# Up-projections as one narrow and one 512-column pass, with the high and low parts of the tokens side by side

## The diff under test

The high and low parts of the tokens become one tensor xhl, so that `xhl[:, kt, :, :]` is 512 columns: high and low. For each tile, the low weights are multiplied with the high tokens (8 matmuls of 256 columns, into the bank's first half), and the high weights with high and low tokens at once (8 matmuls of 512 columns, into the whole bank). A bank now holds one tile, in two halves that must be added: ScalarE copies the second halves of two banks to SBUF, and VectorE adds the first halves. The up slabs of the plain stages alternate between banks 0, 1 and 2, 3; the gate slab always has banks 0, 1 and the value slab 2, 3. The gated stages take the convolution from the SBUF copy, and their splits stand elsewhere in the order. ReLU moves from ScalarE into VectorE's squaring. Up slabs outside the four feed-forward stages still use the old function.

```diff
-        xh = sb("xh", [P, KT, T], F32R)
-        xl = sb("xl", [P, KT, T], F32R)
+        xhl = sb("xhl", [P, KT, 2, T], F32R)
+        pall = ctx.enter_context(nc.psum_tensor("ps", [P, 8, CH], F32))
+        ps = [pall[:, i, :] for i in range(8)]
+        xh, xl = xhl[:, :, 0, :], xhl[:, :, 1, :]
+        def halves(b):
+            return [pall[:, b:b + 2, k * T:(k + 1) * T] for k in range(2)]
...
 # ScalarE, plain stage
-                    nc.scalar.activation(r[:, g % 2, :], ps[g % 2][:, :], ACT.Relu).then_inc(bank_free, 1)
+                    nc.scalar.activation(r[:, g % 2].rearrange("p (a t) -> p a t", t=T), halves(2 * (g % 2))[1], ACT.Copy).then_inc(up_low, 1)
...
 # ScalarE, gated stage
                 def group(g, i=None):
                     up = s0 + 3 * g - 1 if g else s0
+                    act.wait_ge(slab_used, at(i, 12, up + 1))
                     if g:
-                        split(up + LOOKAHEAD, i, 12)
-                    act.wait_ge(slab_used, at(i, 12, up + 1))
-                    mid(2 * (g % 2), cg[:, g % 2], 2 * g, i)
-                    split(up + 1 + LOOKAHEAD if g else up + LOOKAHEAD, i, 12)
-                    act.wait_ge(bank_free, at(i, 8, stage.f0 + 4 + 2 * g + 1))
+                        act.wait_ge(conv_tap, at(i, 16, 2 * (cbase + 2 * g - 1)))
+                    nc.scalar.activation(u[:, 0], halves(0)[1], ACT.Copy).then_inc(up_low, 1)
+                    mid(0, cg[:, g % 2], 2 * g, 2 * g, i)
+                    split(up + LOOKAHEAD, i, 12)
+                    act.wait_ge(conv_tap, at(i, 16, 2 * (cbase + 2 * g + 1)))
                     nc.scalar.activation(sg[:, g % 2, :], ..., ACT.Silu).then_inc(gate_act, 1)
                     act.wait_ge(slab_used, at(i, 12, up + 2))
-                    mid(2 * (g % 2) + 1, cv[:, g % 2], FT2 + 2 * g, i)
-                    if g < CV_GROUPS - 1:
-                        split(up + 2 + LOOKAHEAD if g else up + 1 + LOOKAHEAD, i, 12)
+                    if g:
+                        act.wait_ge(conv_tap, at(i, 16, 2 * (cbase + 2 * g)))
+                    nc.scalar.activation(u[:, 1], halves(2)[1], ACT.Copy).then_inc(up_low, 1)
+                    mid(1, cv[:, g % 2], FT2 + 2 * g, 2 * g + 1, i)
+                    split(up + 1 + LOOKAHEAD, i, 12)
                     act.wait_ge(hid_sq, at(i, 4, base + g + 1))
                     nc.scalar.activation(hh[:, g % 2, :, :]..., h[:, g % 2, :], ACT.Copy).then_inc(hid_hi, 1)
+                    if 0 < g < CV_GROUPS - 1:
+                        split(up + 2 + LOOKAHEAD, i, 12)
...
 # VectorE, plain stage
+                    dve.wait_ge(up_low, at(i, TURN // 2, lbase + g + 1))
+                    nc.vector.tensor_tensor(r2, halves(2 * (g % 2))[0], r2, ALU.add).then_inc(bank_free, 1)
-                    nc.vector.tensor_tensor(h[:, g % 2, :], r[:, g % 2, :], r[:, g % 2, :], ALU.mult).then_inc(hid_sq, 1)
+                    nc.vector.scalar_tensor_tensor(h[:, g % 2, :], r[:, g % 2, :], 0.0, r[:, g % 2, :], ALU.max, ALU.mult).then_inc(hid_sq, 1)
...
 # VectorE, gated stage
+                def sums(part, e, i):
+                    dve.wait_ge(up_low, at(i, 8, lbase + e + 1))
+                    nc.vector.tensor_tensor(u[:, part], halves(2 * part)[0], u[:, part], ALU.add).then_inc(bank_free, 1)
...
                 def group(g, i=None):
                     up = s0 + 3 * g - 1 if g else s0
-                    if g:
-                        split(up + LOOKAHEAD, i, 12)
-                    taps(2 * (g % 2), cg[:, g % 2], 2 * g, 2 * g, i)
-                    split(up + 1 + LOOKAHEAD if g else up + LOOKAHEAD, i, 12)
-                    taps(2 * (g % 2) + 1, cv[:, g % 2], FT2 + 2 * g, 2 * g + 1, i)
+                    sums(0, 2 * g, i)
+                    taps(0, cg[:, g % 2], 2 * g, 2 * g, i)
+                    split(up + LOOKAHEAD, i, 12)
+                    sums(1, 2 * g + 1, i)
+                    taps(1, cv[:, g % 2], FT2 + 2 * g, 2 * g + 1, i)
                     dve.wait_ge(gate_act, at(i, 4, CV_GROUPS * l + g + 1))
...
                     nc.vector.tensor_tensor(h[:, g % 2, :], sg[:, g % 2, :], cv[:, g % 2]..., ALU.mult).then_inc(hid_sq, 1)
-                    if g < CV_GROUPS - 1:
-                        split(up + 2 + LOOKAHEAD if g else up + 1 + LOOKAHEAD, i, 12)
+                    split(up + 1 + LOOKAHEAD, i, 12)
                     dve.wait_ge(hid_hi, at(i, 4, base + g + 1))
                     nc.vector.tensor_tensor(hl[:, g % 2, :, :]..., h[:, g % 2, :], hh..., ALU.subtract).then_inc(hid_lo, 1)
+                    if 0 < g < CV_GROUPS - 1:
+                        split(up + 2 + LOOKAHEAD, i, 12)
...
 # TensorE
+            def slab_wide(s, bank, i=None, step=0, stage=None):
+                slab(s, i, step)
+                wa, wb = pair(s, T)
+                if stage:
+                    pe.wait_ge(bank_free, stage.f0 + 2)
+                for a in range(2):
+                    if stage and a:
+                        pe.wait_ge(bank_free, stage.f0 + 3)
+                    for kt in range(KT):
+                        if stage and a == 0 and kt % 4 == 0:
+                            pe.wait_ge(xh_done, 4 * stage.prep + 3 + kt // 4)
+                        nc.tensor.matmul(ps[bank + a][:, 0:T], wb[:, kt, a * P:(a + 1) * P], xh[:, kt, :], start=(kt == 0), stop=False,
+                                         skip_group_check=True)
+                for a in range(2):
+                    for kt in range(KT):
+                        if stage and a == 0 and kt % 4 == 0:
+                            pe.wait_ge(bank_free, stage.f0 + 3 + kt // 4)
+                        ins = nc.tensor.matmul(ps[bank + a], wa[:, kt, a * P:(a + 1) * P], xhl[:, kt, :, :], start=False, stop=(kt == KT - 1),
+                                               skip_group_check=True)
+                ins.then_inc(slab_used, 1)
...
-                    slab_up(s0 + 2 * g - 1 if g else s0, g % 2, i=i, step=TURN, stage=None if g else stage)
+                    slab_wide(s0 + 2 * g - 1 if g else s0, 2 * (g % 2), i=i, step=TURN, stage=None if g else stage)
...
-                        pe.wait_ge(bank_free, at(i, 8, stage.f0 + 2 * g + a + 1))
-                        slab_up(s + a, 2 * (g % 2) + a, i=i, step=12, stage=None if g or a else stage)
+                        pe.wait_ge(bank_free, at(i, 8, stage.f0 + 2 * g + a + 3 if g else stage.f0 + 2 + 2 * a))
+                        slab_wide(s + a, 2 * a, i=i, step=12, stage=None if g or a else stage)
```

More of the change, by code:

```diff
@@ L66 @@
 SQ_R, SQ_H, SQ_JUNK = 0, 1024, 2048
-CV_G, CV_V, CV_S, CV_H = 0, 1024, 2048, 3072
+CV_G, CV_V, CV_S, CV_H, CV_U = 0, 1024, 2048, 3072, 4096
 GL_G, GL_B, GL_Z, GL_ATT, GL_A01 = 4096, 5120, 6144, 8192, 9216
@@ L186, in build @@
         one_row = sb("one_row", [1, P])
-        ps = [ctx.enter_context(nc.psum_tensor(f"ps{i}", [P, CH], F32)) for i in range(8)]
+        pall = ctx.enter_context(nc.psum_tensor("ps", [P, 8, CH], F32))
+        ps = [pall[:, i, :] for i in range(8)]
+        xh, xl = xhl[:, :, 0, :], xhl[:, :, 1, :]
         ident = con[:, C_IDENT:C_IDENT + P]
@@ L225, in bank2 @@
         def bank2(b):
-            return ps[b][:, :].rearrange("p (a t) -> p a t", t=T)
+            return ps[b].rearrange("p (a t) -> p a t", t=T)
         def bank4(b):
-            return ps[b][:, :].rearrange("p (a t) -> p a t", t=P)
+            return ps[b].rearrange("p (a t) -> p a t", t=P)
+        def halves(b):
+            return [pall[:, b:b + 2, k * T:(k + 1) * T] for k in range(2)]
         def pair(s, n):
@@ L282, in build @@
         sq_done = sem("sq_done")
+        up_low = sem("up_low")
         hid_sq = sem("hid_sq")
@@ L648, in conv, with mid @@
                 cg, cv, sg, h = ar(CV_G, 2, 2, T), ar(CV_V, 2, 2, T), ar(CV_S, 2, CH), ar(CV_H, 2, CH)
-                def mid(bank, dst, ft, i):
+                u = ar(CV_U, 2, 2, T)
+                def mid(part, dst, ft, e, i):
+                    act.wait_ge(bank_free, at(i, 8, stage.f0 + 4 + e + 1))
                     for a in range(2):
                         f = at(i, 8, ft + a)
-                        ins = nc.scalar.activation(dst[:, a, :], bank2(bank)[:, a, :], ACT.Identity,
+                        ins = nc.scalar.activation(dst[:, a, :], u[:, part, a, :], ACT.Identity,
                                                    scale=cw[:, l, 1, bass.ds(f, 1)], bias=cw[:, l, 3, bass.ds(f, 1)])
@@ L847, in _ @@
                     rms_stats(mem, mem_loaded, lambda t: 32)
-                conv(f"conv{l}", l, 2 * SQ_GROUPS + CV_GROUPS * l, 0)
+                conv(f"conv{l}", l, 2 * SQ_GROUPS + CV_GROUPS * l, 2 * CV_GROUPS * l)
                 if l == 0:
@@ L1074, in rope, with ffn @@
                 return nc.vector.tensor_tensor(x, x, tmp, ALU.add)
-            def ffn(name, base):
+            def ffn(name, base, lbase):
                 stage = st[name]
@@ L1081, in group @@
                 def group(g, i=None):
```

(35 more changed lines are left out.)

## The program it belongs to

```python
def sqrelu_mlp(x, w1, w2):      # twice
    return jnp.square(jax.nn.relu(x @ w1)) @ w2

def conv_gated_ffn(h, w_up, conv_w, conv_b, w_down):      # twice
    u = h @ w_up
    up = jnp.pad(u, ((0, 0), (1, 1), (0, 0)))
    u = up[:, :-2] * conv_w[0] + up[:, 1:-1] * conv_w[1] + up[:, 2:] * conv_w[2] + conv_b
    gate, val = u[..., :D_FF_2], u[..., D_FF_2:]
    return (jax.nn.silu(gate) * val) @ w_down
```

## The kernel as it stood

| | before |
|---|---|
| median of 3 runs | 1406.42 us (1406.37 to 1409.41) |
| profiled execution | 1406.45 us, span 1404.6 us |
| TensorE busy | 1352.6 us, 96% of the span |
| weight loads busy | 1196.1 us, 85% |
| VectorE busy | 870.1 us, 62% |
| ScalarE busy | 661.7 us, 47% |
| chain that ended last | TensorE 88%, VectorE 6%, ScalarE 3% |
| mean granted clock | 0.992 |

### One profiled run, no edit

One profiled execution on the slowest core, in us unless ns is written; L12 is line 12 of the kernel. 1 busy time (PEld: TensorE's weight loads), 2 busy tenths in 40 slices (PEclk: granted clock), 3 DMA queues, 4 the chain that ended last, 5 costly groups with the idle time before them and its releaser, 6 DMA issues.

```text
span 1404.6 us, 20256 instructions
## 1 busy us (share of the span) xinstructions
PE 1352.6 (96%) x8456; PEld 1196.1 (85%) x8456; DVE 870.1 (62%) x936; ACT 661.7 (47%) x777; POOL 115.3 (8%) x146
## 2 busy tenths in 40 slices
PE   8978999999999999999997999999999999999997
PEld 6857899997987899999875788899999997899996
DVE  4957655556577755555577564866667544676664
ACT  5443444445644444444553443655555442655552
POOL 2020100000321100001013000100001100000000
PEclk9999999999999999999998999999999999999999
DMA  9531555555442655555650052655556441555550
GB/s 342 192 147 63 209 180 184 196 188 180 150 150 94 221 191 198 180 182 190 213 180 1 9 217 70 230 183 188 194 184 232 144 166 45 184 192 194 180 180 31
DMA packets 34775, 233.56 MB, mean 166 GB/s; under 512 B 3992, under 2 KB 4240, under 8 KB 8464
## 3 DMA queue, kind: packets, MB, share of 16 engines
q1 hardware_dynamic: 30080, 217.07, 43.9%
q0 software_dynamic: 4336, 14.77, 3.1%
q10 hardware_dynamic: 288, 0.72, 0.1%
HBM read 231.49 MB, written 1.05 MB: 166 GB/s over the span
## 4 chain that ended last, share of the span: by engine, by line
PE 88%; DVE 6%; ACT 3%; issue 2%; POOL 1%; DMA 1%; POOLq 0%; SPq 0%; DVEq 0%; ACTq 0%
PE ps L1534 13%; PE ps L1539 13%; PE ps L1535 13%; PE ps L1553 7%; PE ps L1554 7%; PE ps L1555 7%; PE ps L1486 4%; PE ps L1487 4%; PE ps L1488 4%; PE ps L1513 2%; PE ps L1515 2%; PE ps L1514 2%; PE ps L1717 2%; PE ps L1461 1%; PE ps L1691 1%
## 5 line engine op out<-in xcount | busy, mean ns | idle before, releaser
L888 DVE TENSOR_TENSOR wl<-raw,wh 128x2048 fp32r<-128x2048 f32 x201 | 459.5, 2291 | 246.1 <-ACT wh L529 245.9
L529 ACT ACTIVATE wh<-raw 128x2048 fp32r<-128x2048 f32 x205 | 391.5, 1914 | 181.9 <-PE ps L1539 100.9
L1534 PE MATMUL ps<-xh,wh 128*128 128x256 f32 x1544 | 380.0, 284 | 3.0 <-DVE xl L901 2.3
L1535 PE MATMUL ps<-xh,wl 128*128 128x256 f32 x1544 | 378.7, 283 | 0.0
L1534 PEld LDWEIGHTS ps<-xh,wh 128*128 128x128 f32 x1544 | 295.9, 192 | 6.5 <-issue 4.3
L1535 PEld LDWEIGHTS ps<-xh,wl 128*128 128x128 f32 x1544 | 296.1, 192 | 2.1 <-issue 0.2
L1539 PE MATMUL ps<-xl,wh 128*128 128x256 f32 x1544 | 216.7, 283 | 0.0
L1539 PEld LDWEIGHTS ps<-xl,wh 128*128 128x128 f32 x1544 | 199.2, 192 | 0.0
L1553 PE MATMUL ps<-wh,hh 128*128 128x512 f32 x432 | 168.8, 391 | 0.6 <-DVE hl L1085 0.6
L1554 PE MATMUL ps<-wl,hh 128*128 128x512 f32 x432 | 168.7, 390 | 0.0
L1555 PE MATMUL ps<-wh,hl 128*128 128x512 f32 x432 | 168.1, 389 | 0.0
(11 more groups left out here) (212 smaller groups left out, 1503.5 us busy)
## 6 DMA issues: line engine op xcount, KB each, us to landing
raw<-in_w_slabs SPq DMA_DIRECT2D x205, 1024.0 KB, 4.9
qk<-in_mem POOLq DMA_DIRECT2D x2, 1024.0 KB, 5.4
X<-in_x SPq DMA_DIRECT2D x1, 1024.0 KB, 5.7
gains<-in_ln_mix_g POOLq DMA_DIRECT2D x2, 512.0 KB, 5.6
gains<-in_ln_mix_b POOLq DMA_DIRECT2D x2, 512.0 KB, 6.4
gains<-in_ln_ffn_g POOLq DMA_DIRECT2D x2, 512.0 KB, 7.1
gains<-in_ln_ffn_b POOLq DMA_DIRECT2D x2, 512.0 KB, 8.0
gains<-in_mem_norm POOLq DMA_DIRECT2D x2, 512.0 KB, 4.8
```

The lines of the kernel that those rows point to most:

```text
L529: nc.scalar.activation(wh[:, s % RING, :], raw[:, s % LOWS, :], ACT.Copy).then_inc(wh_ready, 1)
L888: nc.vector.tensor_tensor(wl[:, s % LOWS, :], raw[:, s % LOWS, :], wh[:, s % RING, :].bitcast(F32), ALU.subtract)\
L1534: nc.tensor.matmul(o, wa[:, kt, cs], xh[:, kt, :], start=(kt == 0), stop=False)
L1535: nc.tensor.matmul(o, wb[:, kt, cs], xh[:, kt, :], start=False, stop=False)
```

## Expected

TensorE was taken to bound the up/down stages. The terms -14.5 + 0.9 + 2.5 + 1 = -10.1 us gave 1396.3 us, between 1391.5 and 1401.5.

## On the chip

New time over old: 0.996, so close to no change.

The changed kernel takes 1402.13 us (median of 7 runs, 1400.25 to 1403.51), the kernel before 1408.32 us on the same chips (median of 7, 1406.37 to 1409.67): 6.2 us less, ratio 0.996, 95% interval 0.995 to 0.997. The kernel before had 1406.42 us in its first three runs, so 1.9 us of its median lie in the choice of runs. 10.1 us of gain were forecast. The profiled execution of the changed kernel took 1401.9 us (span 1400.1), against 1406.45 us (span 1404.6) before.

The account below looks back on a forecast made before the run.

Parts of the forecast that it names:

- The gain per slab: Up slabs of the feed-forward stages: 32 matmuls become 16 wide ones, 0.19 us less per slab, 76 slabs, 14.5 us.
- The waits: TensorE waits at gated stage ends, 0.9 and 2.5 us, and four stage starts, about 1 us: 4.4 us more.
- The first gated stage's end: Next stage's slab split, 2.29 us, now also stands between product h and hl; TensorE waits about 2.5 us.
- The second's: End of the second gated stage: 1.3 us more in the chain to hl, so TensorE waits about 0.9 us.
- The four stage starts: Less work ahead of the first use of xl and the second bank: 0.3 us each, about 1 us.
- The step that failed: End of the first gated stage: TensorE's wait for hl counted as about 2.5 us in the sum.
- The strongest way to end slower: Gated loop: VectorE delivers wl late, 1 us in each of 22 groups, about 1418 us with tails; slower 0.04.

Follow-up runs that it names:

- a kernel that differs only later: Changed kernel with two VectorE subtractions of 1024 columns between the split's place and hl in the second gated stage's last group; one run, 1405.97 us.

## Afterwards

### Why the prediction was wrong: the gain was right, and more of it was given back

**Main cause.** The change replaces two 256-column matmuls on the same weights by one of 512, which takes 0.20 us out of each of 76 up slabs, and pays for it with a copy and an add that lengthen the chain behind each slab. With the pairs put back to 256 columns and all else left as changed, the kernel took 1414.70 us, against 1402.13 as changed and 1408.35 before. So the wide matmuls bring 12.6 us as placed, and the rest of the change costs 6.4 us; the difference is the measured 6.2 us.

**The gain per slab (forecast 14.5 us): right, about 15.** The prediction multiplied 0.19 us by 76 up slabs. An up slab took 5.57 us against 5.76, and the down slab behind it 5.44 against 5.47. The first stage, free of waits, became 3.39 us shorter for its 16 up slabs, 0.21 each. The Trainium skill, "TensorE: Matmul & The Clock Gate", section "Wait — 56ns, not 53.3ns?", has back-to-back warm matmuls start N / 2.4 GHz plus about 2.5 ns apart. By that figure the merge would save an estimated 16 x 2.5 ns = 0.04 us a slab, 3 us in all. This trace has 120 ns for 256 columns and 228 for 512, with a weight load for each, so a merged pair saves 12 ns; the measurement decides.

**The waits (forecast 4.4 us more): too small, 6.7 us in the profile, of which 0.6 was there before.** These are the waits of TensorE in the four feed-forward stages that are longer than 0.5 us, in the order of the stages:

```profile
478.52 0.49 PE L1601 MATMUL ps<-wh,hh 128*128 128x512 f32 x1 [1.67 <-DVE hl L1102]
...
919.54 2.17 PE L1580 MATMUL ps<-xhl,wl 128*128 128x256 f32 x16 [0.81 <-DVE wl L902]
...
1066.22 0.79 PE L1601 MATMUL ps<-wh,hh 128*128 128x512 f32 x1 [2.83 <-DVE hl L1158]
...
1386.51 0.50 PE L1601 MATMUL ps<-wh,hh 128*128 128x512 f32 x1 [1.41 <-DVE hl L1158]
```

The first gated stage's end was put at 2.5 us and measured 2.83. The second's was put at 0.9 us and measured 1.41: the add found VectorE still in a split until 1380.7, while the copy ended at 1380.3. The four stage starts were priced at 1 us together, for less work ahead of the first low tokens; that wait did not grow. What grew lay a group later: hl of the first group in the second plain stage came after the norms of the memory tokens on VectorE (0.59 became 1.67 us), and one slab's low weights (wl) came 0.81 us late in the first gated stage.

**The step that failed: a wait was priced as idle time only.** The forecast counted the 2.5 us wait at the end of the first gated stage and took TensorE's speed behind it as given. In the first profile 14 matmuls then ran at half clock, 1.2 of 2.4 GHz (0.43 us apart, not 0.228), another 2.8 us: by the forecast's terms the stage was to become 1.4 us shorter (22 x 0.19 us of gain, less 2.5 us of wait at the end and 0.3 at the start), and it became 2.6 us longer. With 11 filler matmuls in the gap hl came as late as before, the clock stayed at 1.00, the stage took 187.16 us and not 190.00, and the kernel 1399.64 us. With the split of the next stage's slab moved behind hl, the wait fell to 1.42 us, the clock stayed full, the stage took 185.74 us and the kernel 1399.47 us. The Trainium skill, "TensorE: Matmul & The Clock Gate", section "What's actually happening", has the clock set by how busy the engine has been recently. The traces agree as far as this: the clock fell behind an idle gap of 2.83 us and stayed at 1.00 with 0.44 us of idle time left in it. But the fall is not certain in each execution: the same wait cost 2.8, 1.6 and 1.4 us in three executions of the changed kernel, and nothing in one of a kernel that differs only later.

**The sum.** Against the forecast of -10.1 us: waits 6.1 us of growth in place of 4.4 add 1.7 us, and the fall of the clock adds 1.4 to 2.8 us. That leaves -5.6 to -7.0 us, and -6.2 was measured. That the sum meets the median is in part luck, as the executions differ by some 3 us in stages outside it. The time, 1402.13 us, lies 0.6 us above the forecast range and 5.8 above the forecast itself; 1.9 of the 5.8 are the later runs of the kernel before, which put its median at 1408.32 and not at 1406.42.

**The strongest way to end slower, VectorE falling behind in the gated loop: it did not come.** One wait of 0.81 us is all that the trace has of it. The order of the splits left enough slack in the loops and too little at the end of the stage.

Open: what decides how long the clock stays low after a given wait. Low stretches in stages that the change leaves alone also differ from execution to execution. Around 345 us five of seven profiled executions of the changed kernel and its variants have one, at about 1.6 us each; around 745 us all have one, and the stretch between the second plain stage and the first gated one takes 237.2 to 240.4 us with it. They account for part of the spread of some 3 us in each kernel's runs. The kernel before seems to have such executions too: of seven runs the one at 1406.43 us had a mean granted clock of 0.992, and the three from 1409.34 to 1409.66 us had 0.990. The changed kernel's seven had 0.989 to 0.990. Whether these stretches are more frequent after the change is not shown, as only one execution of the kernel before was profiled.

### What to carry to other kernels

Merging two matmuls on the same weights into one of 512 columns saves a weight load and a time that can be read from the start-to-start times of the kernel's own 256- and 512-column matmuls; multiplied by the count, this term came out here within 1 us (14.5 forecast, about 15 measured). Then look at the last group of every pipelined stage, where the chain behind the last slab has only one slab of other work to hide in: keep prefetch work for the next stage behind that chain, in each engine's order. Price a wait of TensorE of some 3 us at a stage's end higher than its length, as half-speed matmuls may follow: here they cost up to 2.8 us more.

### What the runs showed of the hardware that was not expected

After waits of 2.6 to 2.9 us of TensorE at the end of a gated stage the granted clock fell in five of six cases seen, at a cost of 1.4 to 2.8 us; after waits of up to 1.7 us in the feed-forward stages it did not fall in any profile. In the one profile with eleven filler matmuls of zeros in the gap, and 0.44 us of idle time left behind them, it stayed at 1.00. A 512-column matmul cost 0.228 us and a 256-column one 0.120, so that halves of a matmul cost 0.012 us more than the whole.
